# Sparse search of the prompt three tiles ahead with a shared ring of four score banks, and the sample's next scores ahead of its values

**Profiler page.** One profiled execution on the slowest core, in us unless ns is written; L12 is line 12 of the kernel. 1 busy time (PEld: TensorE's weight loads), 2 busy tenths in 40 slices (PEclk: granted clock), 3 DMA queues, 4 the chain that ended last, 5 costly groups with the idle time before them and its releaser, 6 DMA issues. The chain is left out here.

```text
span 4504.2 us, 57703 instructions
## 1 busy us (share of the span) xinstructions
PE 3838.2 (85%) x20902; PEld 3158.0 (70%) x20902; DVE 2374.0 (53%) x4698; ACT 1983.0 (44%) x3500; POOL 195.4 (4%) x239
## 2 busy tenths in 40 slices
PE   6999979999557777778768569979999999999998
PEld 6899977777434444444345348779898989989887
DVE  5322237777477787786158333444352534435254
ACT  4111117666467777776434232233342423324243
POOL 0000000000011101001000001100000000000000
PEclk8999989999767788888889789989999999999999
DMA  4345443331421101000399565654454444434454
GB/s 137 100 137 152 128 135 85 84 84 47 111 61 45 43 22 43 22 13 16 57 306 334 130 179 176 189 174 158 135 170 135 150 159 140 164 126 150 150 178 140
DMA packets 454016, 559.04 MB, mean 124 GB/s; under 512 B 94721, under 2 KB 354833, under 8 KB 449469
## 3 DMA queue, kind: packets, MB, share of 16 engines
q1 hardware_dynamic: 437138, 500.72, 37.0%
q0 software_dynamic: 16592, 54.55, 3.9%
HBM read 444.82 MB, written 110.36 MB: 123 GB/s over the span
## 5 line engine op out<-in xcount | busy, mean ns | idle before, releaser
L2322 DVE TENSOR_TENSOR w_lo<-w_raw,w_hi 128x2048 fp32r<-128x2048 f32 x192 | 440.1, 2292 | 644.2 <-ACT w_hi L2287 629.9
L2287 ACT CAST w_hi<-w_raw 128x2048 fp32r<-128x2048 f32 x192 | 366.0, 1906 | 569.6 <-PE ps_y L2272 541.6
L2251 PE MATMUL ps_u<-h_hi,w_hi 128*128 128x384 f32 (+1 forms) x1536 | 504.9, 329 | 49.7 <-DMA h_lo<-h2lo 28.1
L2252 PE MATMUL ps_u<-h_lo,w_hi 128*128 128x384 f32 (+1 forms) x1536 | 502.6, 327 | 0.0
L2253 PE MATMUL ps_u<-h_hi,w_lo 128*128 128x384 f32 (+1 forms) x1536 | 502.3, 327 | 0.0
L2270 PE MATMUL ps_y<-w_hi,hid_hi 128*128 128x512 f32 x1088 | 423.5, 389 | 0.5 <-DVE w_lo L2322 0.4
L2272 PE MATMUL ps_y<-w_hi,hid_lo 128*128 128x512 f32 x1088 | 423.4, 389 | 0.0
L2271 PE MATMUL ps_y<-w_lo,hid_hi 128*128 128x512 f32 x1088 | 423.3, 389 | 0.0
L339 PE MATMUL ps_u<-hT_hi,wi_hi 128*128 128x436 f32 (+1 forms) x920 | 338.1, 367 | 16.7 <-DVE hT_lo L468 13.5
L341 PE MATMUL ps_u<-hT_hi,wi_lo 128*128 128x436 f32 (+1 forms) x920 | 333.4, 362 | 0.0
L340 PE MATMUL ps_u<-hT_lo,wi_hi 128*128 128x436 f32 (+1 forms) x920 | 332.8, 362 | 0.0
(11 more groups left out here) (279 smaller groups left out, 7728.7 us busy)
## 6 DMA issues: line engine op xcount, KB each, us to landing
w_raw<-in_w_up SPq DMA_DIRECT2D x96, 1024.0 KB, 5.6
w_raw<-in_w_down SPq DMA_DIRECT2D x96, 1024.0 KB, 4.9
k_rows_b<-in_cache_b_k SPq DMA_DIRECT2D x32, 1024.0 KB, 12.0
v_rows_b<-in_cache_b_v SPq DMA_DIRECT2D x32, 1024.0 KB, 13.9
part_hi<-o_hi SPq DMA_DIRECT2D x68, 218.0 KB, 2.0
part_lo<-o_lo SPq DMA_DIRECT2D x68, 218.0 KB, 2.2
wi_raw<-in_w_in SPq DMA_DIRECT2D x18, 512.0 KB, 4.5
mx<-mixed SPq DMA_DIRECT2D x17, 512.0 KB, 6.7
```

The source lines that it names most:

```text
L2251: pe.matmul(out, w_hi[s][:, c], h_hi[:, k, 0:w], start=(k == 0), stop=False)
L2252: pe.matmul(out, w_hi[s][:, c], h_lo[:, k, 0:w], start=False, stop=False)
L2287: act.copy(w_hi[i % 2][:, :], raw[i % RAW][:, :]).then_inc(ev("w_hi"), 1)
L2322: nc.vector.tensor_tensor(w_lo[i % 2][:, :], raw[i % RAW][:, :], w_hi[i % 2][:, :].bitcast(FP32), ALU.subtract)\
```

**Timings so far.**

| what | us |
|---|---|
| median of 3 runs (4513.16 to 4518.88) | 4517.45 |
| profiled execution, its span | 4506.13, 4504.2 |
| TensorE busy | 3838.2 (85%) |
| VectorE busy | 2374.0 (53%) |
| ScalarE busy | 1983.0 (44%) |

**Reference program.**

```python
dots = einsum('bthd,bsd->bths', iq, ik_all) * D_IDX ** -0.5      # 8 index heads
score = einsum('bth,bths->bts', iw * H_IDX ** -0.5, relu(dots))
score = where(adm, score, -inf)                                   # chunks of 64
sel_score, sel = top_k(score, 256)
logits = einsum('btkgd,btnkd->btkgn', qg, k_sel) * HEAD_DIM ** -0.5 + bias
p = softmax(where(valid, logits, -inf)); out = einsum('btkgn,btnkd->btkgd', p, v_sel)
```

**Patch.** In the prompt's phase the index scores of tile t are spread over both groups of tile t-3, the opening and the first eight halvings over tile t-2, the last four halvings over the first group of tile t-1 and the finishing steps, cut finer, over its second group. Three score rows are kept instead of two, one buffer of index queries instead of two, four turned blocks instead of five. The output turn loses its own bank and takes a place in the score ring, which has four banks. In the sample's sparse phase keys have two buffers, and the next stream's scores come ahead of this stream's values; the forget phase keeps its order.

```diff
-        NQ, NTB, NR, NPT, LAG, FLAG = 3, 2, 3, 5, 2, 5
+        NQ, NTB, NR, NPT, LAG, FLAG = 4, 2, 3, 4, 2, 5
...
+        NBUF = {"index": 1, "head": 2}
...
-        score = [sb(f"score{i}", [P, SEQ]) for i in two]
+        score = [sb(f"score{i}", [P, SEQ]) for i in range(3)]
...
-        ps_f = pb("ps_f")
...
-            t = x // 2 + 2
-            index = [("index", t, h, c) for h in range(HI) for c in range(len(index_chunks(t)))] if x % 2 == 0 and t in indexed else []
-            early = [(t, s) for s in EARLY] if x % 2 and t in indexed else []
-            late = ([(t - 1, s) for s in LATE] if t - 1 in indexed else []) + [(t - 1, "mask")] if x % 2 and t - 1 < NT else []
-            n = max(len(scores), len(turns))
+            n = max(len(scores), len(turns), 6)
...
+        def place(kind, items, first, last):
+            for i, item in enumerate(items):
+                ticks[first + i * (last - first) // len(items)][kind].append(item)
+
+        for t in indexed:
+            units = [("index", t, h, c) for h in range(HI) for c in range(len(index_chunks(t)))]
+            if t == indexed[0]:
+                place("qk", units, begin[0], begin[1])
+                place("steps", [(t, s) for s in [*OPEN, *ON_ACT]], begin[1], begin[2])
+            else:
+                first = max(1, 2 * (t - 3))
+                place("qk", units, begin[first] + 2 - (t == indexed[1]), begin[2 * (t - 2)] - 2 + (t == indexed[1]))
+                place("steps", [(t, s) for s in OPEN], begin[2 * (t - 2)], begin[2 * (t - 2)] + 2)
+                place("steps", [(t, s) for s in ON_ACT], begin[2 * (t - 2)] + 2, begin[2 * (t - 1)])
+            place("steps", [(t, s) for s in range(len(ON_ACT), BISECT)], begin[2 * (t - 1)] + 2, begin[2 * (t - 1) + 1])
+            place("steps", [(t, s) for s in LAST], begin[2 * (t - 1) + 1], begin[2 * t] - 1)
...
+            x = group_ended(k - FLAG)
+            if x is not None:
+                ring["final", x] = len(released)
+                released.append(("mixed_out", x + 1))
...
-                if n >= 2 and kind == "index":
-                    sp.wait_ge(ev("index_scored"), i0[indexed[n - 2] + 1])
...
+                if n >= 1 and kind == "index":
+                    sp.wait_ge(ev("index_scored"), i0[indexed[n - 1] + 1])
...
-                if x:
-                    pe.wait_ge(ev("mixed_out"), x)
+                n = ring["final", x]
+                name, value = released[n - NQ]
+                pe.wait_ge(ev(name), value)
...
+            scores(0)
+            if sparse:
+                turn_keys(1)
             for b in range(DB):
-                scores(b)
-                if b + 1 < DB:
+                if sparse and b + 1 < DB:
+                    scores(b + 1)
+                if not sparse and b + 1 < DB:
                     turn_keys(b + 1)
                 values(b)
+                if not sparse and b + 1 < DB:
+                    scores(b + 1)
+                if sparse and b + 2 < DB:
+                    turn_keys(b + 2)
```

More of the change, by code:

```diff
@@ L866, in prompt_sparse_phase @@
         v = sb("v", [P, NT, KVA * HD])
-        q_hi = {k: [sb(f"q_hi_{k}{p}", [P, 8, P], F32R) for p in two] for k in KINDS}
-        q_lo = {k: [sb(f"q_lo_{k}{p}", [P, 8, P], F32R) for p in two] for k in KINDS}
+        NBUF = {"index": 1, "head": 2}
+        q_hi = {k: [sb(f"q_hi_{k}{p}", [P, 8, P], F32R) for p in range(NBUF[k])] for k in KINDS}
+        q_lo = {k: [sb(f"q_lo_{k}{p}", [P, 8, P], F32R) for p in range(NBUF[k])] for k in KINDS}
         ident = sb("ident", [P, P])
@@ L914, in prompt_sparse_phase @@
         ON_ACT = range(8)
-        EARLY = ["open", *ON_ACT]
-        LATE = [*range(8, BISECT), "first", "second"]
+        OPEN = ["least", "most"]
+        LAST = ["count", "below", "top", "take", "top again", "take again", "mask"]
         def exp_parts(t):
@@ L927, in prompt_sparse_phase @@
         i0 = {t: sum(HI * len(index_chunks(x)) for x in indexed if x < t) for t in range(NT + 1)}
-        ticks = []
+        ticks, begin = [], []
         for x in range(NX + 1):
@@ L940, in prompt_sparse_phase @@
                 new[i * max(1, n - 2) // len(scores)]["qk"].append(a)
-            for i, a in enumerate(index):
-                new[i * n // len(index)]["qk"].append(a)
             for i, b in enumerate(turns):
                 new[i * n // len(turns)]["turn"] = b
[L945 to L948, removed]
             pending = []
@@ L951, in prompt_sparse_phase @@
                 for a in tick["qk"]:
-                    if a[0] == "head" and a[3] == len(head_chunks(groups[x][0])) - 1:
+                    if a[3] == len(head_chunks(groups[x][0])) - 1:
                         pending += [(x, a[2], part) for part in range(len(exp_parts(groups[x][0])))]
@@ L955, in prompt_sparse_phase, with group_ended @@
                 tick["exps"], pending = pending[:upto], pending[upto:]
+            begin.append(len(ticks))
             ticks += new
-        ticks += [{"qk": [], "turn": None, "steps": [], "exps": []} for _ in range(FLAG + 3)]
+        ticks += [{"qk": [], "turn": None, "steps": [], "exps": []} for _ in range(FLAG + 4)]
+        def place(kind, items, first, last):
[13 more added lines that the diff above has]
+            place("steps", [(t, s) for s in LAST], begin[2 * (t - 1) + 1], begin[2 * t] - 1)
+        ticks[begin[1] + 1]["steps"].append((1, "mask"))
+        def group_ended(k):
+            b = ticks[k]["turn"] if 0 <= k < len(ticks) else None
+            return b[0] if b and b[1] == groups[b[0]][0] else None
         ring = {}
@@ L960, in prompt_sparse_phase @@
         heads = indexes = 0
-        for tick in ticks:
+        for k, tick in enumerate(ticks):
             for a in tick["qk"]:
@@ L969, in prompt_sparse_phase @@
                     released.append(("relu_out", indexes))
-        def group_ended(k):
-            b = ticks[k]["turn"] if 0 <= k < len(ticks) else None
-            return b[0] if b and b[1] == groups[b[0]][0] else None
+            x = group_ended(k - FLAG)
+            if x is not None:
+                ring["final", x] = len(released)
+                released.append(("mixed_out", x + 1))
         def halves_used(x):
@@ L988, in load_q @@
             def load_q(kind, n, t):
-                b = n % 2
-                if n >= 2 and kind == "index":
-                    sp.wait_ge(ev("index_scored"), i0[indexed[n - 2] + 1])
-                elif n >= 2:
+                b = n % NBUF[kind]
+                if n >= 1 and kind == "index":
+                    sp.wait_ge(ev("index_scored"), i0[indexed[n - 1] + 1])
+                elif n >= 2 and kind == "head":
                     sp.wait_ge(ev("head_scored"), a0[2 * (t - 1)])
@@ L1024, in _ @@
             sp.dma_start(iw[:, :, :], d["iw_s"][0:SEQ, :].rearrange("(t p) h -> p t h", p=P)).then_inc(ev("iw_in"), 16)
-            load_q("index", 1, indexed[1])
             for q in range(1, 4):
@@ L1028, in _ @@
                 load_v(q)
+            load_q("index", 1, indexed[1])
             for t in range(2, NT):
@@ L1040, in store, with check_bad, add_near @@
                 pool.dma_start(dst, mixed[x % 4][:, :, :].rearrange("p j e -> p (j e)")).then_inc(ev("sw_st_mixed", x % 4), 16)
-            for t in range(NT):
+            def check_bad(t):
+                pool.wait_ge(ev("bad_ready"), indexed.index(t) + 1)
+                nc.gpsimd.partition_all_reduce(bad_any[:, :], bad[:, :], P, REDUCE_ADD).then_inc(ev("bad_summed"), 1)
+            def add_near(t):
                 s = (t + 1) * P
-                if t in indexed:
-                    pool.wait_ge(ev("bad_ready"), indexed.index(t) + 1)
-                    nc.gpsimd.partition_all_reduce(bad_any[:, :], bad[:, :], P, REDUCE_ADD).then_inc(ev("bad_summed"), 1)
+                w = min(2 * P, s)
                 if t == 0:
@@ L1049, in _ @@
                 pool.wait_ge(ev("mask_ready"), t + 1)
-                w = min(2 * P, s)
                 for m in range(KVA):
@@ L1056, in _ @@
                     nc.gpsimd.tensor_tensor(near_mask[:, heads, 2 * P - w:2 * P], last, near[:, heads, 2 * P - w:2 * P], ALU.add).then_inc(ev("near_ready"), 1)
[L1057 to L1060, removed]
+            for k, tick in enumerate(ticks):
+                if k in begin[:NX:2]:
+                    add_near(begin.index(k) // 2)
+                for t, step in ticks[k - 1]["steps"] if k else ():
+                    if step == "take":
+                        check_bad(t)
+                if group_ended(k - FLAG - 2) is not None:
+                    store(group_ended(k - FLAG - 2))
             for p in range(4):
@@ L1079, in score_unit @@
                     c0, w = index_chunks(t)[c]
-                    b, m, done = indexed.index(t) % 2, 0, "index_scored"
-                    pe.wait_ge(ev("q_in_index", b), 16 * 8 * (indexed.index(t) // 2 + 1))
+                    b, m, done = 0, 0, "index_scored"
```

(95 more changed lines are left out.)

**Effect.** Faster: a run takes 0.95% less time than it did.

The changed kernel took 4473.79 us (median of 4 runs, 4471.62 to 4476.04) against 4518.16 us for the kernel before (4 runs): ratio 0.9905, interval 0.9891 to 0.992. It is 44.4 us faster; 85 us were forecast. The profiled execution of before was a quick one, 4506.13 us, so the two traces differ by 33.0 us only (4504.2 and 4471.2 us of span).

The account below looks back on a forecast made before the run. The prompt's sparse phase was taken as bound by the order of work, with a floor of VectorE's 725.10 us plus some 50 us. The sum was 4517 - 75 (prompt) - 10 (sample) = 4432 us, range 4385 to 4495 us.

Parts of the forecast that it names:

- bound by the order of the work and not by one engine: Prompt's sparse phase: no engine full, VectorE busiest at 725.10 of 955.00 us; at most 180 us could go.
- TensorE's 130.3 us of waiting for evictions: Prompt's sparse phase: TensorE's wait for VectorE to empty score banks, expected to shrink by rather more than half.
- those 75 us: Prompt's sparse phase: expected cut in TensorE's eviction wait, about 75 us, subtracted whole from the kernel's time.
- spreading the index scores and the search, and cutting its long steps: Prompt's sparse phase: evening work over a tile's halves, counted with the fourth bank in one gain of about 75 us.
- late refills of the single index-query buffer: Prompt's sparse phase, between tiles: twelve at 9.6 us, 115 us against a halved 45 us gain, about 4587 us; slower 0.08.
- the sample's reordered scores: Sample's sparse phase: next batch's scores put ahead should hide TensorE's 12.0 us wait for the exponential; 10 us counted.

**Why the prediction was half right.**

The main cause of the gain is the fourth bank of the score ring, the banks that TensorE's score units take in turn and that VectorE (head scores) and ScalarE (index scores) empty. Put alone into the kernel before, the shared ring of four banks gave 28.0 us (4517.21 to 4489.26 us); all the rest of the change (the schedule, for short), with three banks, cost 11 us (4528.16 us); both together gave 44.4 us (4518.16 to 4473.79 us). So the schedule is worth 15.5 us, and that only on four banks: 4489.26 against 4473.79 us.

Why the two together give more than their sum can be read from TensorE's waits in the prompt's phase, though no run tests it by itself. The wait for evictions (until VectorE has emptied a score bank) was 130.3 us before, 42.5 us with the ring alone, 155.3 us with the schedule alone and 98.4 us with both. The waits for ScalarE's copies, of turned blocks and of outputs, were 35.5 and 53.1 us before, 87.6 and 58.7 us with the ring alone, 4.9 and 7.8 us with the schedule alone and 9.4 and 13.6 us with both. Each part alone cuts one kind of wait while another grows; together both kinds are below what they were.

- *That the phase is bound by the order of the work and not by one engine.* Borne out for VectorE, the busiest of the three. With 46.4 us of VectorE's search work left out of the changed kernel, the time fell by 9.2 us only. The other two engines were not tested in this way.
- *That TensorE's 130.3 us of waiting for evictions would shrink by more than half, and that the kernel would gain those 75 us.* This step failed, twice over. The wait shrank by 31.9 us, to 98.4 us. And a wait that goes is not time that comes: with the ring alone it shrank by 87.8 us while the kernel gained 28.0 us (22.7 us in the prompt's phase of the two traces), and TensorE then stood 87.6 us instead of 35.5 us for ScalarE's copies of the turned blocks. The prediction took the wait of one engine as if the others were idle behind it; in the trace of before VectorE was at work through 100.0 of those 130.3 us and ScalarE through 62.6 us.
- *That spreading the index scores and the search, and cutting its long steps, is a gain beside the bank.* As it was put, wrong. In tile 11 (128 of the prompt's rows, taken as two groups of four heads) VectorE's work went from 23.80 and 42.69 us in the two groups to about 29 and 37 to 38 us, with three banks as with four. But the tile took 83.6 us before, 85.9 us levelled with three banks, 79.4 us levelled with four, and 78.8 us with four banks and no levelling. With three banks ScalarE waited 173.1 us for TensorE's scores instead of 104.1 us. A likely reason is that index units now stand between head units in both groups, and TensorE, which follows the list in order, stands at a head unit whose bank is not free; this was not tested apart. With all index scores in one group again, on four banks, the kernel took 4480.78 us against 4473.79 us, with intervals that overlap. What the schedule did give shows at the phase's end: tiles 13 to 15, which no longer hold the index scores of tile 15, took 202.2 us with the ring alone, as before, and 175.6 us with the full change, while tile 0 grew from 22.2 to 37.3 us. Whether the finer cut or the earlier start of the search pays was not tried apart.
- *That late refills of the single index-query buffer could cost 9.6 us twelve times and turn the sign.* They came late, 38.2 us in nine waits, and were the right risk to name, but not at that price. The 9.6 us were no refill: they are the wait for the phase's first load of index queries, and one of 10.9 us remains in a kernel that loads them once. Without any refill the kernel took 4457.38 us, 16.4 us less; the prompt's phase in the traces got 7.8 us shorter. Tile 0 alone, with the first refill and its 12.3 us, got 10.1 us shorter; the later refills mostly changed what TensorE waited for, and its eviction wait rose from 98.4 to 133.4 us when they were gone.
- *That the sample's reordered scores would hide 12.0 us of waiting for the exponential and gain 10 us.* The wait went and no gain is seen. Now the scores of the next stream need that stream's mask rows a stream earlier, and the load was not moved: TensorE waited 26.1 us for it. These are two of TensorE's waits in the sample's sparse phase after the change:

```profile
PE ps_l_a L1782 <- DMA mask_a<-mask_s: 26.1, 4, 8.6
...
PE ps_out_a L1805 <- ACT pT_a L1868: 2.5, 8, 0.3
```

  From the first key turned to the last output this phase took 156.2 and 164.5 us in two traces with the old order, and 155.4 to 162.4 us in six with the new one. The term of the sum should have been about 0.

The direction held, and 4473.79 us lay inside the range of 4385 to 4495 us; the gain was half of the 85 us forecast. That it lay inside owes something to luck: the eviction wait did not pay as the sum had it, and part of the gain came at the phase's end, which the sum has no term for. It fell short by 41 us (85 less 44.4). In the traces the prompt's phase gave 39.9 us against 75, about 35 us too little, and the sample's phase gave nothing of its 10 us; the two traces differ by less than the medians, so these parts add up to 41 us only roughly.

The Trainium skill's page "PSUM — Partial Sum Buffer", under "Specifications (TRN2)", counts 8 banks per partition. The kernel's layout agrees with that, 4 score banks, 2 of turned blocks and 2 of outputs: a deeper score ring had to be taken from another user, here the output turn. Sharing the ring with it costs 15.1 us in which score units wait for a bank of the turn.

**What to carry to other kernels.**

When three engines work in lockstep and each is busy 72 to 76% of a phase, do not subtract a wait from the time: ask what the waiting engine meets next, and expect a fraction (28.0 us came back of 87.8 us here, 9.2 us of 46.4 us of work). Before work is interleaved more finely, look at how far the feeding engine can run ahead: with three banks the finer interleaving here cost 11 us although it levelled VectorE, and with four the whole change gained 44.4 us. When a consumer is moved earlier, move its loads too, and check the single buffers at the start of the phase, where a late load stops everything. Before a wait is priced as a repeated one, look at where in the phase it stands: the 9.6 us here were a first load.

**What the runs showed that was not expected.**

- Two parts of one change that add to 17.0 us when each is run alone (28.0 and -11.0 us) gave 44.4 us together.
- Of nine late loads that held TensorE for 38.2 us in all, the first alone held it 12.3 us, and tile 0, where it stands, is the only tile that got much shorter without them (10.1 us); the others were mostly covered by evictions that TensorE then waited for instead.
- TensorE's granted clock over tiles 4 to 12 rose from 0.81 to 0.86 as their length fell from 614.7 to 589.7 us; in tile 11 it fell from 1.00 to 0.88 in the first group and rose from 0.72 to 0.89 in the second, where TensorE had been busy 29.61 of 48.20 us. TensorE's busy time over tiles 4 to 12 hardly changed, 444.72 and 446.62 us.
